# The last normalisation as two three-operand VectorE operations per tile

**Profile.** One profiled execution on the slowest core, in us unless ns is written; L12 is line 12 of the kernel. 1 busy time (PEld: TensorE's weight loads), 2 busy tenths in 40 slices (PEclk: granted clock), 3 DMA queues, 4 the chain that ended last, 5 costly groups with the idle time before them and its releaser, 6 DMA issues.

```text
span 1076.2 us, 16056 instructions
## 1 busy us (share of the span) xinstructions
PE 911.1 (85%) x6653; PEld 603.8 (56%) x6653; DVE 424.9 (39%) x843; ACT 206.0 (19%) x470; POOL 168.9 (16%) x268
## 2 busy tenths in 40 slices
PE   1999999999989776888888899739999999999800
PEld 1678888887767654777886354514444444444300
DVE  6433345526546864554534443550000000000067
ACT  3311231322212221111112011101111112111111
POOL 8100000001247205220040100010000000000043
PEclk9989999999999667688767799659999999999955
DMA  9142222222101111100004700687999999999261
GB/s 254 35 141 59 60 59 59 59 60 67 33 14 28 42 43 30 40 1 1 2 1 163 207 24 36 237 304 269 386 400 375 404 403 398 412 393 423 94 204 68
DMA packets 74564, 169.16 MB, mean 157 GB/s; under 512 B 16684, under 2 KB 50064, under 8 KB 70160
## 3 DMA queue, kind: packets, MB, share of 16 engines
q1 hardware_dynamic: 61668, 145.64, 37.2%
q0 software_dynamic: 4496, 15.86, 4.9%
q10 hardware_dynamic: 8348, 6.93, 2.1%
HBM read 150.92 MB, written 17.50 MB: 156 GB/s over the span
## 4 chain that ended last, share of the span: by engine, by line
PE 77%; DVE 11%; ACT 2%; issue 2%; DMA 1%; POOL 1%; ACTq 0%; POOLq 0%; DVEq 0%
PE banks L1691 15%; PE banks L2113 11%; PE banks L1686 7%; PE banks L2109 6%; PE banks L2133 6%; PE banks L2038 5%; PE banks L2128 3%; DVE arena L1360 2%; PE banks L1883 1%; PE banks L2094 1%; PE banks L1882 1%; PE banks L1695 1%; PE banks L1873 1%; PE banks L2054 1%; PE banks L1764 1%
## 5 line engine op out<-in xcount | busy, mean ns | idle before, releaser
L1691 PE MATMUL banks<-arena 128*128 128x288 f32 x704 | 178.6, 415 | 0.7 <-ACT arena L738 0.7
L1691 PEld LDWEIGHTS banks<-arena 128*128 128x128 f32 x704 | 135.9, 195 | 38.0 <-ACT arena L738 0.8
L2113 PE MATMUL banks<-arena 128*64 128x512 f32 x544 | 120.5, 596 | 0.0
L1570 DVE TENSOR_TENSOR arena<-arena,banks 128x128 f32<-128x128 f32 (+1 forms) x34 | 12.1, 356 | 269.3 <-ACT arena L985 269.3
L2113 PEld LDWEIGHTS banks<-arena 128*64 128x64 f32 x544 | 37.6, 137 | 74.9 <-issue 74.9
L1686 PE MATMUL banks<-arena 128*128 128x128 f32 (+1 forms) x640 | 74.0, 276 | 0.0
L1686 PEld LDWEIGHTS banks<-arena 128*128 128x128 f32 (+1 forms) x640 | 71.9, 181 | 1.6
L646 POOL DMA_INDIRECT arena<-x_rows,arena x17 | 15.7, 925 | 346.0 <-PE banks L2094 235.3
L2109 PE MATMUL banks<-arena 128*32 128x256 f32 x1088 | 63.5, 386 | 0.9 <-ACT arena L971 0.9
L2133 PE MATMUL banks<-arena 128*64 128x512 f32 x272 | 62.1, 599 | 0.0
L2038 PE MATMUL banks<-arena 128*128 128x512 f32 x128 | 57.8, 612 | 5.0 <-ACT arena L936 5.0
(11 more groups left out here) (493 smaller groups left out, 1418.4 us busy)
## 6 DMA issues: line engine op xcount, KB each, us to landing
arena<-we_gate SPq DMA_DIRECT2D x17, 2048.0 KB, 15.4
arena<-we_up SPq DMA_DIRECT2D x17, 2048.0 KB, 20.1
arena<-we_down SPq DMA_DIRECT2D x17, 2048.0 KB, 20.8
arena<-w_in SPq DMA_DIRECT2D x30, 512.0 KB, 4.0
y_slots<-arena ACTq DMA_DIRECT2D x34, 128.0 KB, 8.1
arena<-w_out SPq DMA_DIRECT2D x1, 4096.0 KB, 12.8
y_slots<-arena ACTq DMA_DIRECT2D x68, 32.0 KB, 10.3
arena<-x_prompt SPq DMA_DIRECT2D x4, 512.0 KB, 8.1
```

The lines of the kernel that those rows point to most:

```text
L1570: dve.tensor_tensor(hid[:, part], hsl[:, part], up, ALU.mult).then_inc(q_["hid_ready"], 1)
L1691: ins = pe.matmul(out[:, c], w[:, k, :], xT[:, k, c], start=k == 0, stop=k == KD - 1)
L2113: ins = pe.matmul(A[64 * q:64 * q + 64, :].rearrange("p (g f) -> p g f", g=2), xsT[p_][:, k, 0:64], wgu[:, :, k, 256 * q:256 * q + 256], s ...
```

**Starting point.**

| | us |
|---|---|
| median of 3 runs | 1083.84 |
| lowest and highest | 1078.72, 1086.41 |
| the profiled execution's own time | 1077.93 |
| its span, first to last instruction | 1076.2 |
| PE busy | 911.1 (85%) |
| DVE (VectorE) busy | 424.9 (39%) |
| ACT (ScalarE) busy | 206.0 (19%) |
| POOL (GpSimd) busy | 168.9 (16%) |

**Task.**

```python
def layer_norm(x, g, b, eps=LN_EPS):
    mu = x.mean(-1, keepdims=True)
    var = jnp.square(x - mu).mean(-1, keepdims=True)
    return ((x - mu) * lax.rsqrt(var + eps)) * g + b
...
x = layer_norm(ALPHA * x + moe(x, ...), ln2_g, ln2_b)
```

**Change tried.** ScalarE's pass over the tile and GpSimd's addition of the bias vector are removed. VectorE computes (y - mean) * gain in one `scalar_tensor_tensor` right behind the moments, and, once the square root is there and its reciprocal taken, y * rstd + bias in a second one; the small operation that made minus mean times reciprocal is gone. Both stand in the order of their own tile: the gain of a tile is no longer put behind the moments of the next. SyncE's stores wait for the second operation.

```diff
@@ gpsimd
-            for i in range(TILES):
-                n = rows(i)
-                pool.wait_ge(q_["y_gained"], i + 1)
-                pool.tensor_tensor(xln[0:n, i, :], xln[0:n, i, :], l2b[0:n], ALU.add).then_inc(q_["y_ready"], 1)
@@ scalar
                 act.activation(rstd[0:n, i:i + 1], mv[0:n, i, 1:2], ACT.Sqrt).then_inc(q_["ln_std"], 1)
-                act.wait_ge(q_["y_scales"], i + 1)
-                y = xln[0:n, i, :]
-                act.activation(y, y, ACT.Identity, bias=mv[0:n, i, 0:1], scale=rstd[0:n, i:i + 1]).then_inc(q_["y_normed"], 1)
@@ vector
                 dve.tensor_scalar(mv[0:n, i, 1:2], mv[0:n, i, 1:2], 1e-5, None, ALU.add).then_inc(q_["ln_moments"], 1)
-
-            def last_scales(i):
+                link(dve.scalar_tensor_tensor(out=y, in0=y, scalar=mv[0:n, i, 0:1], in1=l2g[0:n], op0=ALU.subtract, op1=ALU.mult))
+
+            def last_gain(i):
                 n = rows(i)
+                y = xln[0:n, i, :]
                 dve.wait_ge(q_["ln_std"], TILES + i + 1)
                 link(dve.reciprocal(rstd[0:n, i:i + 1], rstd[0:n, i:i + 1]))
-                dve.scalar_tensor_tensor(out=mv[0:n, i, 0:1], in0=mv[0:n, i, 0:1], scalar=-1.0, in1=rstd[0:n, i:i + 1], op0=ALU.mult, op1=ALU.mult).then_inc(q_["y_scales"], 1)
-
-            def last_gain(i):
-                n = rows(i)
-                dve.wait_ge(q_["y_normed"], i + 1)
-                dve.tensor_tensor(xln[0:n, i, :], xln[0:n, i, :], l2g[0:n], ALU.mult).then_inc(q_["y_gained"], 1)
+                dve.scalar_tensor_tensor(out=y, in0=y, scalar=rstd[0:n, i:i + 1], in1=l2b[0:n], op0=ALU.mult, op1=ALU.add).then_inc(q_["y_ready"], 1)
 
             def last_norms(ready):
                 for i in range(TILES):
                     ready(i)
                     last_moments(i)
-                    if i:
-                        last_gain(i - 1)
-                    last_scales(i)
-                last_gain(PT)
+                    last_gain(i)
```

**Estimate beforehand.** VectorE was taken to bound the tail after the last expert: the tile's period falls from 7.83 to 6.93 us, five periods end at about 1066.2 instead of 1072.69, the tail shortens by 6.4 us, giving 1077.4 us, range 1072 to 1082.

**After the run.** New time over old: 0.9922, so faster.

| | before | after |
|---|---|---|
| median of 22 runs, us | 1082.5 | 1070.97 |
| lowest and highest, us | 1073.29, 1093.09 | 1064.46, 1087.0 |
| ratio, with its 95% interval | | 0.9922 (0.9894 to 0.9951) |
| span of the profiled execution, us | 1076.2 | 1067.7 |
| PE busy in it, us | 911.1 | 909.5 |

The ratio is of undisturbed runs alone, the medians are of all runs; the ratio is the better measure, and says 8.4 us of 1082.5 (0.0078 x 1082.5), with an interval from 5.3 to 11.5 us. "Last stage" is used throughout: from the start of VectorE's first combining operation to the end of the last tile's last pass. It is 6.31 us shorter, which lies within the interval.

A forecast was written before the change was run, and what follows sets the result against it.

The forecast's parts named there:

- The reading that VectorE was held by GpSimd: In the tail, the 128x1 scaled-mean operation's 2.32 us is VectorE held up by GpSimd's addition on the way to SBUF.
- The sum: Tile's period in the tail after the last expert: 7.83 - 2.24 - 0.03 - 1.13 + 1.30 + 1.20 = 6.93 us.
- a term that the sum took off without saying what it stands for: In the tile's period in the tail, 0.03 us subtracted between the 2.24 and the 1.13 us, with no explanation.
- The prediction's own end of 1066.2: Last tile's end in the tail: five periods from 1031.47 end at about 1066.2, where before it was done at 1072.69.
- the stated 6.4: The tail after the last expert gets shorter by 6.4 us, with the store behind it taking the same 3.5 us.
- The rival: In the tail, new operations or gathers hold VectorE longer, each new pass about 2.3 us, kernel about 1088; no chance given.

**Why the prediction was right, and by which terms.**

**The main cause.** GpSimd's 128x1024 additions, which stood beside VectorE's work, held VectorE. Before, a 128x1 operation with two tensor inputs of VectorE took 2.32 us whenever such an addition had just begun, and 0.16 us in the first tile, where none had:

```profile
1036.30 0.16 DVE L1602 SCALAR_TENSOR_TENSOR arena<-arena 128x1 f32<-128x1 f32 x1
```

The last stage is counted from the start of VectorE's first combining operation to the end of the last tile's last pass. With only that addition moved to VectorE, and ScalarE's pass left in, it fell from 41.22 to 36.43 us; the whole change brought it to 34.91. So 4.79 of the 6.31 us that the stage lost come from GpSimd's addition going, and 1.52 from ScalarE's pass going after that. In the 4.79 the hold is the large term: the four held operations gave back 8.7 us (2.32 to 0.16 each), of which VectorE's own additions in those tiles took 5.0 again (1.26 each), and 1.2 more came from the very last addition, with only the store behind it (from the last gain's start to the stage's end 3.63 us with GpSimd, 2.47 with VectorE).

**The reading that VectorE was held by GpSimd** was right, and is shown by dose and by kind. With half of the columns added, the addition took 1.26 us and the untouched small operation 1.25. With the small operation written with one tensor input, it took 0.21 us beside the addition, as in the tile without one, and the next operation with two tensor inputs took 3.27 us instead of 1.27. And with additions put beside the changed kernel whose result nobody reads, its stage grew from 34.91 to 42.47 us. The Trainium skill says the same in "SBUF — State Buffer", section "Who interferes with whom": a VectorE instruction with two SBUF inputs contends with a GpSimd instruction that reads SBUF, one with at most one input outside the two-port modes doesn't. The traces agree, with 2.32 us for two inputs and 0.21 for one beside the same addition.

**The sum** said that 2.24 us of hold go per tile, and two passes of about 1.30 and 1.20 us take the place of one of 1.13, so that the tile's period falls from 7.83 to 6.93 us. It measured 6.98. Of the 0.05 us between, 0.03 are a term that the sum took off without saying what it stands for; before, the small operation started 0.03 us after GpSimd's addition. That time didn't go: from the reciprocal's start to that of VectorE's next operation 0.20 us pass before and after. The stage was to end 34.7 us after its start and did after 34.91. The prediction's own end of 1066.2 makes it 6.5 us shorter (1072.69 - 1066.2), not the stated 6.4; 6.31 was measured. So that slip of 0.1 us brought the forecast nearer by luck, and changes nothing of weight.

**Where the gain lies** the prediction had in its numbers without stressing it. The second to fourth tile took 0.85 us less each, 2.57 together. The first grew from 4.91 to 6.98 us, since before, it had no addition beside it and its gain pass was put off into the second; that took 2.07 back. The last tile, from its first combining operation to the stage's end, went from 12.80 to 6.99 us: it had held a small operation of 2.32 us, the fourth tile's gain, and then the pass through ScalarE, VectorE and GpSimd in turn with nothing to hide behind. Told by work, not by tile, 8.7 us of hold went in four tiles, and the 4.94 us behind the last small operation (1067.75 to 1072.69); what is left between these and 6.31, about 7.3 us, is the net cost on VectorE of ten new passes in place of four gains.

**The rival**, new passes or gathers that cost about 2.3 us each on VectorE and a kernel of 1088 us, did not come: the passes took 1.27 and 1.28 us, also in the first tile, where GpSimd was issuing gathers beside them (its last one from 1034.36 to 1035.76, while a pass ran from 1035.21). It was the gather that took longer, 1.40 us for the 0.91 of the one before it.

**The time.** Forecast were 1077.4 us, from 1083.84, that is 6.4 less. By the ratio of 0.9922 the same start gives 1075.4 us, which is 8.4 less, with 5.3 to 11.5 allowed by the interval. The forecast change lies inside, and the stage's 6.31 us do too; what the ratio has beyond that is not shown to be an effect of the change. The median of the 22 runs after, 1070.97 us, is lower than that and just under the range's low end of 1072; the two medians are 11.5 us apart, more than the ratio says, so the forecast's size is borne out by the stage's length rather than by the medians. The stage's start alone, before anything that was changed, moved by 7.8 us between the executions of seven kernels.

**Dropping ScalarE's pass** wasn't priced by itself in the prediction. It is worth 1.52 us when GpSimd no longer adds (36.43 to 34.91), and dropping it costs 1.29 when GpSimd does (41.22 to 42.51, with the second pass in its cheaper form of 0.75 us). The two parts can't be added up from their separate effects.

**What to carry to other kernels.**

When a tiny VectorE operation shows microseconds, look at what GpSimd does at that moment, and compare the same line where GpSimd is idle; "busy" in the profile includes being held. Work moved to GpSimd to relieve VectorE isn't free if VectorE runs operations with two tensor inputs meanwhile: here GpSimd's addition of 2.34 us cost VectorE 2.16 us, where VectorE would have added by itself in 1.22. And judge a change of the last tile's path by the last tile: a chain over three engines hides behind other tiles until there are none left.

**What the runs showed of the hardware.**

- The hold asks how many tensors the VectorE operation reads, not how large they are: an operation with two inputs of 128x1 was held 2.16 us beyond its 0.16, one with two inputs of 128x1024 took 3.27 us for 1.27, and one with a single input of 128x1 took 0.21 us with the addition beside it and without. No run has a full-width operation with one input beside an addition.
- It isn't quite the whole of the addition's recorded time. A held pass of 1.28 us ended 1.07 us after the addition did (1052.97 + 3.27 = 1056.24, the addition 1052.82 + 2.35 = 1055.17; 1.09 and 1.08 in the two other tiles), so it got going some 0.2 us before the addition's recorded end. And an addition that came while a pass ran cost the next pass 1.32 us, not 2.3. GpSimd's recorded spans are rough, so these two are observations and no mechanism is claimed.
- Either engine can be the one that waits. With GpSimd's addition coming just after a two-input pass, the addition took 3.31 us and the pass after it 3.24. But the recorded starts don't always tell which: where an addition was recorded 0.57 us after a pass's start, with a gather of GpSimd's ending just before it, the pass took 3.57 us and the addition 1.91.
- The same float32 addition of 128x1024 takes 2.34 us on GpSimd and 1.22 on VectorE, 1.9 to 1. The Trainium skill, "GPSIMD Engine Reference", section "Elementwise — side-by-side cycle accounting", has 1.96 to 1 at twice the length; this case has no run at that length, and its ratio is close.
